# One TensorE loop over steps 1 to 15 of a chunked delta rule, turned round, with its addresses computed ahead of use

**Trace summary.** The page is one execution under the profiler, slowest core; times in us unless marked ns, Lnnn a source line. Parts: engine busy times, 40 slices in busy tenths (PEclk is TensorE's granted clock), DMA queues, the critical chain, the costliest instruction groups (busy, mean ns, idle before and its releaser), DMA issues.

```text
span 2188.3 us, 40876 instructions; the slowest of 8 cores (2153.4 to 2188.3 us)
## 1 busy us (share of the span) xinstructions
PE 1594.2 (73%) x15369; PEld 1132.0 (52%) x15369; DVE 861.8 (39%) x1837; ACT 644.1 (29%) x1289; POOL 429.3 (20%) x408
## 2 busy tenths in 40 slices
PE   1777886999998886777199687748766767777662
PEld 1323434777786775445176555536544555555441
DVE  2699663656665776335522111111211111111015
ACT  4568642444444443233021111111101111111014
POOL 1154004334333442111011011101101101111000
PEclk9867786778988998777599888879878888888885
DMA  8989998389999797995849999999999999999988
GB/s 204 120 101 119 111 111 96 46 96 105 104 108 108 88 99 98 221 246 136 146 149 206 186 217 204 201 192 202 225 177 220 227 226 223 206 205 215 174 164 316
DMA packets 91929, 361.14 MB, mean 165 GB/s; under 512 B 6288, under 2 KB 13328, under 8 KB 82576
## 3 DMA queue, kind: packets, MB, share of 16 engines
q0 software_dynamic: 74656, 310.55, 86.4%
q1 hardware_dynamic: 17136, 48.81, 6.5%
HBM read 530.43 MB, written 113.25 MB: 294 GB/s over the span
## 4 chain that ended last, share of the span: by engine, by line
PE 32%; another core or an unknown queue 13%; DMA 7%; DVE 3%; issue 2%; ACT 2%; POOL 0%; SPq 0%; DVEq 0%; ACTq 0%; POOLq 0%
PE ps L806 18%; PE ps L786 10%; DMA h_rows<-arena,idx 4%; DMA h_rows<-arena 2%; PE ps L711 2%; PE ps L720 1%; DMA arena<-h_rows 1%; PE ps L773 1%; DVE selb L1392 1%; PE ps L764 1%; ACT arena L1101 0%; PE ps L730 0%; DVE arena L1489 0%; DVE sel L1392 0%
## 5 line engine op out<-in xcount | busy, mean ns | idle before, releaser
L806 PE MATMUL ps<-arena 128*128 128x256 bf16 x4096 | 546.3, 293 | 249.6 <-DVE arena L1458 163.0
L806 PEld LDWEIGHTS ps<-arena 128*128 128x128 bf16 x4096 | 424.1, 105 | 372.6 <-issue 268.9
L1458 DVE TENSOR_TENSOR arena<-arena,ps 128x256 bf16<-128x256 f32 x256 | 107.5, 420 | 643.7 <-ACT arena L1084 643.7
L786 PE MATMUL ps<-arena 128*128 128x512 bf16 x1024 | 273.4, 396 | 34.5 <-DMA arena<-wdn 31.1
L1084 ACT ACTIVATE arena<-ps 128x256 f32<-128x256 f32 x256 | 96.4, 383 | 607.5 <-PE ps L806 607.5
L375 PE MATMUL ps<-arena 128*128 128x512 bf16 x512 | 155.4, 471 | 45.6 <-ACT arena L860 27.1
L786 PEld LDWEIGHTS ps<-arena 128*128 128x128 bf16 x1024 | 103.7, 102 | 120.6 <-issue 51.2
L649 PE MATMUL ps<-arena 64*64 64x128 f32 (+1 forms) x2560 | 153.1, 261 | 15.6 <-issue 6.7
L649 PEld LDWEIGHTS ps<-arena 64*64 64x64 f32 x2560 | 126.5, 140 | 32.7 <-issue 28.9
L1164 DVE SCALAR_TENSOR_TENSOR arena<-arena,cw 128x2048 f32<-128x2048 f32 x48 | 135.9, 2832 | 10.4 <-ACT arena L862 5.8
L375 PEld LDWEIGHTS ps<-arena 128*128 128x128 bf16 x512 | 57.9, 115 | 135.7 <-issue 133.0
(11 more groups left out here) (245 smaller groups left out, 2301.8 us busy)
## 6 DMA issues: line engine op xcount, KB each, us to landing
arena<-wgu POOLq DMA_DIRECT2D x20, 4096.0 KB, 71.8
pre_gu<-wgu POOLq DMA_DIRECT2D x12, 4096.0 KB, 43.2
arena<-pre_gu POOLq DMA_DIRECT2D x12, 4096.0 KB, 68.1
arena<-wdn POOLq DMA_DIRECT2D x20, 2048.0 KB, 70.9
pre_dn<-wdn POOLq DMA_DIRECT2D x12, 2048.0 KB, 60.3
arena<-pre_dn POOLq DMA_DIRECT2D x12, 2048.0 KB, 71.3
arena<-x SPq DMA_DIRECT2D x32, 512.0 KB, 10.9
h_rows<-arena SPq DMA_DIRECT2D x16, 512.0 KB, 12.4
```

The source lines that it names most:

```text
L786: op = e.matmul(pf(jc * 2 + half), HTT[:, fc, jc * 128:(jc + 1) * 128], WDN[u % 3][:, fc % 8, half * 512:(half + 1) * 512], start=(fc == 0 ...
L806: op = e.matmul(pf(hb)[:, gu * 256:(gu + 1) * 256], WGU[u % 3][:, gu, dc, (fc % 8) * 128:(fc % 8 + 1) * 128], XG[e_ % 2][:, dc, :], start= ...
L1458: e.tensor_tensor(out=HTT[:, fc, :], in0=SGs[fc % 2][:, :], in1=pf(4 + fc % 2)[:, 256:512], op=ALU.mult).then_inc(S["e_ht"], 1)
```

**Old kernel.**

| what | value |
| --- | --- |
| time, median of 3 runs | 2183.18 us (2179.72 to 2183.27) |
| the profiled execution's own time | 2189.93 us |
| its span, slowest core (core 4) | 2188.3 us |
| spans of the 8 cores | 2153.4 to 2188.3 us |
| TensorE matmul busy in the span | 1594.2 us (73%) |
| VectorE, ScalarE, GpSimd busy | 861.8, 644.1, 429.3 us |
| weight and cast queue (software dynamic DMA) | 310.55 MB, 86.4% of 16 engines' span |

**Computes.**

```python
kk = jnp.einsum('bhncd,bhnsd->bhncs', k, k)
a_mat = jnp.where(strict, beta[..., :, None] * kk * decay, 0.0) + jnp.eye(CHUNK)
rhs = jnp.concatenate([v * beta[..., None], k * (beta * jnp.exp(g))[..., None]], axis=-1)
sol = lax.linalg.triangular_solve(a_mat, rhs, left_side=True, lower=True, unit_diagonal=True)
u, w = sol[..., :Dv], sol[..., Dv:]
qk = jnp.where(incl, jnp.einsum('bhncd,bhnsd->bhncs', q, k) * decay, 0.0)
def step(S, xs):
    q_c, k_c, u_c, w_c, qk_c, gl_c = xs
    v_new = u_c - jnp.einsum('bhcd,bhde->bhce', w_c, S)
    o_c = jnp.einsum('bhcd,bhde->bhce', q_c, S) + jnp.einsum('bhcs,bhse->bhce', qk_c, v_new)
    S = S * jnp.exp(gl_c)[..., None, None] + jnp.einsum('bhcd,bhce->bhde', k_c, v_new)
    return S, o_c
...
o = jnp.swapaxes(o_fwd + o_bwd, 1, 2)
o = _rmsnorm(o, head_norm_w) * jax.nn.silu(z.reshape(B, T, H, Dh))
```

**Modification.** The two loops and the written-out step 15 become one loop over steps 1 to 15, whose counter runs in bytes (256 a step). The step is cut at the point behind `pe_power_sum` 4: step 0's first part stands ahead of the loop, and an iteration holds the second part of one step and the first part of the next. The second part of step 15 stands behind the loop. The head norm's transposes stand behind a branch on the counter. A new helper, `hold`, computes the register of an operand ahead of its use (24 at the head of the iteration, 16 behind the transposes of the first part, 8 in the second part).

```diff
-            pe_step(e, chunk_bytes(0), first=True, head=False, last=False)
-            with e.Fori(1, 10) as t:
-                pe_step(e, chunk_regs(e, t), first=False, head=False, last=False)
-            with e.Fori(10, NTC - 1) as t:
-                pe_step(e, chunk_regs(e, t), first=False, head=True, last=False)
-            pe_step(e, chunk_bytes(NTC - 1), first=False, head=True, last=True)
+            pe_first_part(e, chunk_bytes(0), first=True)
+            with e.Fori(256, NTC * 256, 256) as i:
+                a = chunk_regs(e, i)
+                for d_ in range(2):
+                    pe_dv(e, d_)
+                    for h in range(4):
+                        hold(e, a, KTB, a.at[d_] + h * 2 * T, MOVING)
+                        hold(e, a, KTB, a.at[d_] + h * 2 * T, STATIONARY)
+                        hold(e, a, QTB, a.at[d_] + h * 2 * T, MOVING)
+                for c in CX:
+                    pe_power_sum(e, c, 5)
+                with e.If(i > 10 * 256):
+                    for d_ in range(2):
+                        pe_head(e, d_)
+                pe_last_part(e, a)
+                pe_first_part(e, a, first=False)
+            for c in CX:
+                pe_power_sum(e, c, 5)
+            for d_ in range(2):
+                pe_head(e, d_)
             tail = chunk_bytes(NTC)
+            pe_last_part(e, tail)
...
-        def chunk_regs(e, t):
+        def chunk_regs(e, i):
 
             a = At()
-            a.at = [e.snap(t * 256), e.snap((NTC - 1) * 256 - t * 256)]
-            a.before = [e.snap(a.at[0] - 256), e.snap(a.at[1] + 256)]
-            a.vals = [e.snap(a.before[0] * 4), e.snap(a.before[1] * 4)]
-            a.qkt = e.snap((t - 1) % 2 * 1024)
+            i = i.with_bounds(min_val=256, max_val=(NTC - 1) * 256, guaranteed_mod_val=0, out_of_modulus=256)
+            a.at = [i, e.snap((NTC - 1) * 256 - i)]
+            a.before = [i - 256, a.at[1] + 256]
+            a.vals = [i * 4 - 1024, a.at[1] * 4 + 1024]
+            a.qkt = e.snap(((i + 256) & 256) * 4)
             a.in_regs = True
             return a
...
+        def hold(e, a, flat, start, k):
+
+
+            if a.in_regs:
+                e.lower_ap(flat[:, bass.ds(start, 256)] if k == MOVING else flat[:, bass.ds(start + 254, 2)])
+
...
-        def pe_step(e, a, first, head, last):
+        def pe_first_part(e, a, first):
...
+            if not first:
+                for d_, c in enumerate(CX):
+                    for h in range(4):
+                        hold(e, a, QTB, a.before[d_] + h * 2 * T, STATIONARY)
+                        hold(e, a, c.QKB, a.qkt + h * 256, STATIONARY)
             for c in CX:
                 pe_square(e, c)
...
-            if not last:
-                for d_ in range(2):
-                    pe_dv(e, d_)
-            for c in CX:
-                pe_power_sum(e, c, 5)
-            if head:
-
-                for i in range(2):
-                    pe_head(e, i)
+
+        def pe_last_part(e, a):
+
             for c in CX:
 
                 e.wait_ge(S["du_rv" + c.d], 5)
...
+            for d_ in range(2):
+                for h in range(4):
+                    hold(e, a, VTB, a.vals[d_] + h * 256, MOVING)
             for c in CX:
                 e.wait_ge(S["du_pt" + c.d], 8)
```

**Effect.** Faster: a run takes 1.3% less time than it did.

The changed kernel takes 2153.04 us (median of 4 runs, 2148.09 to 2157.51) where the kernel before takes 2182.0 us: a ratio of 0.987 with a 95% interval of 0.9854 to 0.9885. A later timing, again beside the kernel before, gave 2132.68 us against 2167.82 us, 0.9839 (0.9812 to 0.9866).

The account below looks back on a forecast made before the run. The prediction took TensorE to bound the delta stage (busy 56.35 of 60 us). It summed 44 + 8 - 5 = 47 us gained, took off 7 us to leave 40 us, and forecast 2143 us, 2122 to 2168 us 8 times in 10.

Parts of the forecast that it names:

- The main cause: Delta stage loop: register instructions move from between matmuls to behind work that keeps TensorE busy, where its sequencer can run ahead.
- the 3.13 us: Looped step, first product of k to first squaring: excess over written-out step 15, put down to registers between matmuls.
- if all of it hides, 14 looped steps gain 44 us: Delta stage loop: if the register work hides entirely behind queued TensorE work, 14 x 3.13 = 44 us gained.
- Code: 8 us forecast: Power sums: four copies of the step become one and a part; about half of 17.2 us issue stalls, 8 us, goes.
- Branch and turn: 5 us against: Loop: branch and loop's turn stand where matmuls are queued; 0.3 us a step counted against them, 5 us.
- I take off 7 us: Taken off the gain: bunched weight copies meet the next stage's loads and stores; faster evictions already end some waits; 7 us.

**Why the prediction was right, and where a step of it failed.**

The forecast was 2143 us, in a range of 2122 to 2168 us; the kernel took 2153.04 us. The direction and the main cause were right. The expected gain was 40 us, the measured one 29 us (ratio 0.987, 0.9854 to 0.9885). That it came so near is in part luck: the largest term of the sum was nearly twice too large, and the code gave somewhat more than its term.

**The main cause.** Computing the addresses ahead of use made the looped step short. In the kernel before, registers stood between one matmul and the next: the 16 products of k and q took 3.15 us in a loop step and 1.13 us with constant addresses. After the change they take 1.11 us, and a step without the head norm takes 27.06 us instead of 29.4. With the addresses computed at use again, and the single loop kept, a step was back at 29.52 us, the loop part of the stage 23.3 us longer, and the ratio to the kernel before 0.9947 (0.9914 to 0.9979) instead of 0.987 and 0.9839.

**What the 3.13 us were.** The prediction put the whole difference between a looped and a written-out step (6.79 against 3.66 us) down to register instructions. That was two thirds of the story. The registers cost 3.15 - 1.13 = 2.02 us. The other 1.1 us were mostly the clock: at or among the sparse products, the granted clock fell from 1.00 to 0.50 (2.4 to 1.2 GHz) and stayed there until the squaring, so that four bf16 products took 0.59 instead of 0.39 us. The written-out step 15 of the kernel before gives the same price: on three cores the clock fell there too, and the same matmuls with the same constants took 4.85 to 4.88 instead of 3.66 us, 1.2 us more. After the change the clock is 1.00 at that place in most steps, and with addresses at use it was 0.50 again.

**The step that failed: "if all of it hides, 14 looped steps gain 44 us".** Undoing it, with the addresses computed at use again, cost 23.3 us in the loop part, and not 44. It did not all hide. The 24 addresses behind the decay matmuls left 0.28 us of idle time, those behind the merge none that shows. The 16 behind the transposes left 1.35 us on issue in nearly every step. TensorE's stream has just waited 0.41 us there for the second transposes' input, which VectorE writes, so only four transposes are queued and the registers outlast them. As a rough estimate from these rows an address costs 0.08 us: 2.02 / 24 among the products before, and 1.35 / 16 as what stays visible of the 16. With the 16 computed at use again, the idle time went, and a step took 26.3 to 26.4 us. So a plain step gained 2.4 and not 3.13 us. The five steps with the head norm, which the forecast counted like the others, gained less: from 31.0 to 31.9 us, the first pass left out, they came to 29.2 us in 16 of 40 cases over the cores and to 29.8 to 31.1 us in the other 24; in the two of these on core 4 that took 30.70 and 31.06 us the clock fell again around the squaring, to 0.72 and 0.69. The Trainium skill, "Advanced Engine Details and Errata", section "Sequencer and Instruction Queues", says that other engine instructions can be read and queued while a control instruction executes. The trace agrees for the 24, where 2.5 us of decay matmuls stand ahead, and for the 16 it shows that this helps only as far as something is queued.

**Code: 8 us forecast.** The power sums' idle time on issue fell from 17.2 to 9.5 us, 3.9 of which are the new 0.28 us per iteration; the rest, 5.6 us, and 2.0 us on the merge are first passes. So about 10 us of stalls went, a little more than forecast. With three copies of the body put back and the addresses held, stalls of 2.8 and 1.3 us returned in the second copy and of 3.2 and 1.4 us in the third. At the end this part is worth about 5 us: 2137.79 against 2132.68 us on one chip, with overlapping intervals.

**Branch and turn: 5 us against.** They cost nothing that shows. 0.28 us in each of 14 iterations, 3.9 us, stand ahead of the last power sum, but they are the 24 addresses': with addresses at use and the branch and the loop kept they were gone, and with three copies and no branch they were there.

**"I take off 7 us" for copies and evictions.** The size was near by luck, the mechanism missed. It was not a contention behind the stage, but a longer wait in its tail, 8.4 to 13.1 us over the cores instead of 3.1 to 3.8. With shorter steps the seven pairs of weight copies fill DMA (busy 1.00 and 1.02 in the two stretches that had 0.95 and 0.78). GpSimd, which issues its work in order, then stood for 27.30 us at the issue of the output projection's weights. The head norm's square, VectorE's sum and the last products of TensorE waited behind it: 12.04 us where it had been 3.12. With the seventh pair issued behind the stage, GpSimd did not wait, TensorE waited 3.62 us, and the tail was 8.8 us shorter; but the row stores of the next stage then waited for the pair, and the kernel was slower than before (1.0064, 1.0046 to 1.0082). The Trainium skill, "Perfetto Trace Analysis", section "DMA Instruction — SWDGE (GPSIMD)", says that the profiled end of such an issue is that of the descriptors, not of the data. The trace agrees: the issue's row is 0.95 us long, at 817.87 us, and on that core the projection's first matmul waited for the weights until 838.53 us.

Because of that wait, the two parts do not add. The stage shrank by 33.2 us with both, by 17.5 us without the held addresses, by 31.4 us with three copies; and with the 16 badly placed addresses computed at use again the loop part lost 13.4 us more, of which 7.2 us came back in the tail, and at the end the kernel could not be told from the change (0.9847 against 0.987 and 0.9839).

**What to carry to other kernels.**

In a loop with register addresses, compare a looped step with a written-out one, row by row: the difference is what the addresses cost, and the granted clock says how much of it is clock. Compute addresses where the engine has long work queued, not behind a wait, since each cost some 0.08 us here (estimated above) that only queued work hid. When one engine gets faster, look at what the others issue by the same steps: here background copies took back part of the gain, and an engine that issues loads in order carried their backlog into the critical chain.

**What had not been expected of the hardware.**

The granted clock fell to 0.50 although the profile shows no idle time of TensorE over 0.5 us there. In the step shown of the kernel before, idle times of 0.22, 0.42 and 0.49 us came first, then matmuls every 0.11 to 0.21 us; the clock was 0.58 over the stretch from 512 to 513 us and 0.50 from there to 519. With addresses at use again it fell later in the same work, 0.75 over 523 to 526 us and 0.50 behind. After the change, with matmuls every 0.055 us between shorter idle times (0.21, 0.44, 0.23 us), it stayed at 1.00 through most steps. So holding the addresses keeps the clock up in most steps, and undoing it brings the fall back. That the spacing alone decides is not shown: the idle time ahead of the products differs too (0.49 and 0.44 against 0.23 us), in the written-out step 15 of the kernel before the clock fell on three cores among products 0.055 us apart, and after the change it still fell in some steps, around the 1.32 us idle time ahead of the squaring (0.68 over 574 to 579 us). What it takes stays open.

GpSimd's issue of a load can hold its whole stream: 13.55 us of idle time before and 27.30 us after on core 4, 37.80 us on core 0 with still shorter steps, and none with one pair of copies fewer ahead of it. That it is the queue of copies that holds it is shown only by that last run.
